# A decoder block on eight cores: two transposes of the linear-attention stage by DMA, and two PSUM banks for scores and states

### What does this kernel compute?

```python
b = cumsum(log_a) within a chunk
q_in, k_in = q * DK**-0.5 * exp(b), k * exp(-b)
k_st = k * exp(b_last - b)
attn = (q_in @ k_in.T) * causal
o = attn @ v + q_in @ state
state = exp(b_last) * state + k_st.T @ v
o = rmsnorm(o, g_gla)                     # over the 256 values of a head
y_gla = (o * silu(z_gla)) @ w_proj_gla
...
merged = sigmoid(gate_mla) * y_mla + sigmoid(gate_gla) * y_gla
out = rmsnorm(x + merged @ w_out, g_final)
```

### Which lines change?

The scaled keys (`kstT` to `kstt`, 128 x 256 bf16) and the normed values (`ogn` to `ognT`, 128 x 512 bf16) are turned by DMAs with transpose, issued by SP. TensorE's transposes of both and ScalarE's copy of the keys go. `ognT` is a new pair of SBUF buffers; `st2b` moves one step later in the list. The PSUM banks 2 and 6, which held the turned tiles, become second banks for the scores (`A`) and the state products (`ps`). Three waits for the last turned tile become waits for `v_zog`, which VectorE counts up in `st2b`.

```diff
 def order_gla():
...
-    for i in range(2 * NT + 3):
+    for i in range(2 * NT + 4):
...
-        if 0 <= i - 3 < 2 * NT:
-            out.append(("st2b", i - 3))
+        if 0 <= i - 4 < 2 * NT:
+            out.append(("st2b", i - 4))
...
+    ognT = [r3(at(o_K + 4096 + 1024 * i, BF16, 512), 4) for i in range(2)]
...
         elif st[0] == "st0":
-            B.take(("A", st[1]), 0)
-            if st[1] // 2 < NT - 1:
-                B.take(("kt", st[1]), 2)
+            B.take(("A", st[1]), (0, 2)[st[1] % 2])
         elif st[0] == "st1":
...
-                B.take(("ps", st[1]), 5)
-        elif st[0] == "st2b":
-            B.take(("ot", st[1]), 6)
+                B.take(("ps", st[1]), 5 + st[1] % 2)
...
 # sp_program
-        e.wait_ge(*drained(LAST_OT))
+        e.wait_ge(v_kmul, 16)
+        for st in GLA:
+            if st[0] == "kst":
+                u = st[1]
+                e.wait_ge(v_kst, u + 1)
+                if u >= 2:
+                    e.wait_ge(*full(("ps", u - 2)))
+                engine.dma_start(out=kstt[u % 2], in_=kstT[u % 2].rearrange("p l d -> p (l d)"), transpose=True).then_inc(d_kst[u % 2], 16)
+            elif st[0] == "st2a":
+                u = st[1]
+                e.wait_ge(*drained(("o", u)))
+                if u >= 2:
+                    e.wait_ge(v_zog, u - 1)
+                engine.dma_start(out=ognT[u % 2], in_=ogn[u % 2], transpose=True).then_inc(d_ogn[u % 2], 16)
+
+        e.wait_ge(v_zog, 2 * NT)
...
 # pe_program, st0
-                if t < NT - 1:
-                    e.wait_ge(v_kst, u + 1)
-                    b = bank_free(("kt", u))
-                    for l in range(2):
-                        mm = engine.transpose(out=bank_b(b)[:, l * 128:(l + 1) * 128], in_=kstT[u % 2][:, l, :], identity=ident_b)
-                    last_of(("kt", u), mm)
...
 # pe_program, st1
-                    evacuated(("kt", u))
+                    e.wait_ge(d_kst[u % 2], 16 * (u // 2 + 1))
...
-            elif st[0] == "st2b":
-                u = st[1]
-                evacuated(("o", u))
-                b = bank_free(st and ("ot", u))
-                for kc in range(4):
-                    mm = engine.transpose(out=bank_b(b)[:, kc * 128:(kc + 1) * 128], in_=ogn[u % 2][:, kc * 128:(kc + 1) * 128], identity=ident_b)
-                last_of(("ot", u), mm)
...
 # act_program
-            elif st[0] == "st0":
-                u = st[1]
-                if u // 2 < NT - 1:
-                    b = filled(("kt", u))
-                    if u >= 2:
-                        filled(("ps", u - 2))
-                    engine.activation(out=kstt[u % 2], in_=r3(bank_b(b)[:, 0:256], 2), func=AF.Copy).then_inc(B.drained[b], 1)
...
 # dve_program, kst
-                    filled(("kt", u - 2))
+                    e.wait_ge(d_kst[u % 2], 16 * (u // 2))
...
 # dve_program, st2a
-                    filled(("ot", u - 2))
+                    e.wait_ge(d_ogn[u % 2], 16 * (u // 2))
...
 # dve_program, st2b
-                b = filled(("ot", u))
+                e.wait_ge(d_ogn[u % 2], 16 * (u // 2 + 1))
...
-                TT(out=zsl, in0=r3(bank_b(b)[:, 0:512], 4), in1=zsl, op=ALU.mult).then_inc(B.drained[b], 1)
+                TT(out=zsl, in0=ognT[u % 2], in1=zsl, op=ALU.mult).then_inc(v_zog, 1)
```

More of the change, by code:

```diff
@@ L532, in build_program @@
     v_qmul, v_kmul = sem("v_qmul"), sem("v_kmul")
+    d_kst, d_ogn = [sem(f"d_kst{i}") for i in range(2)], [sem(f"d_ogn{i}") for i in range(2)]
+    v_zog = sem("v_zog")
     v_kst, a_sbf, a_oss, g_oms, g_ors = sem("v_kst"), sem("a_sbf"), sem("a_oss"), sem("g_oms"), sem("g_ors")
@@ L556, in build_program @@
     LAST_O = [("O", 30), ("O", 31)]
-    LAST_OT = ("ot", 2 * NT - 1)
     def sp_program(engine):
@@ L976, in pe_program @@
                 e.wait_ge(v_wg, 2 * (m // 4) + 2)
-                evacuated(LAST_OT)
+                e.wait_ge(v_zog, 2 * NT)
                 for kc in range(8):
```

### What does the profiler show before the change?

How to read it: one execution, slowest core, us unless ns; L and a number is a source line. 1 busy time by engine, 2 the same in 40 slices (tenths; PEclk the granted TensorE clock), 3 DMA queues, 4 the chain that set the end, 5 groups by cost and what they waited for, 6 DMA issues and landing times.

```text
span 770.8 us, 12506 instructions; the slowest of 8 cores (766.3 to 770.8 us)
## 1 busy us (share of the span) xinstructions
PE 724.5 (94%) x3892; PEld 354.0 (46%) x3892; DVE 392.3 (51%) x647; ACT 444.1 (58%) x798; POOL 59.9 (8%) x153
## 2 busy tenths in 40 slices
PE   3788988989999999999999999899999999999996
PEld 2534444444444444433345666444444444444442
DVE  5667554564355131366648888623222243333676
ACT  6577578888888798666667777432222111111544
POOL 4212010000000000000002332310000000000000
PEclk9999999999999999999999999999999999999999
DMA  7986080000000000600060000399020200000697
GB/s 159 228 194 117 6 133 17 4 15 1 1 15 1 1 1 1 109 1 0 1 110 2 3 1 2 65 177 211 14 55 0 55 1 0 1 1 1 197 305 261
DMA packets 12704, 47.56 MB, mean 62 GB/s; under 512 B 2513, under 2 KB 3025, under 8 KB 10594
## 3 DMA queue, kind: packets, MB, share of 16 engines
q0 software_dynamic: 3312, 19.47, 15.3%
q1 hardware_dynamic: 9330, 27.32, 11.6%
HBM read 56.28 MB, written 8.39 MB: 84 GB/s over the span
## 4 chain that ended last, share of the span: by engine, by line
PE 77%; ACT 7%; issue 6%; DMA 4%; DVE 4%; POOL 1%; ACTq 0%; DVEq 0%; SPq 0%; POOLq 0%
PE psum L984 14%; PE psum L913 9%; PE psum L897 7%; PE psum L994 7%; PE psum L979 7%; PE psum L867 6%; PE psum L885 5%; PE psum L800 5%; DMA arena<-x 4%; PE psum L973 4%; PE psum L904 2%; PE psum L763 2%; ACT arena L1096 2%; PE psum L778 1%; ACT arena L1111 1%
## 5 line engine op out<-in xcount | busy, mean ns | idle before, releaser
L1096 ACT ACTIVATE arena<-psum 128x1024 bf16<-128x1024 f32 (+1 forms) x160 | 146.1, 935 | 30.3 <-PE psum L867 16.1
L1186 ACT ACTIVATE arena<-psum 128x512 f32<-128x512 f32 x64 | 38.2, 597 | 155.3 <-PE psum L984 155.3
L984 PE MATMUL psum<-arena 128*128 128x512 bf16 x512 | 121.0, 379 | 0.0
L867 PE MATMUL psum<-arena 96*128 96x512 bf16 (+1 forms) x320 | 89.1, 347 | 2.4 <-ACT arena L1096 2.0
L913 PE MATMUL psum<-arena 128*128 128x512 bf16 x384 | 89.0, 379 | 1.3 <-ACT arena L1152 1.3
L885 PE MATMUL psum<-arena 128*128 128x512 bf16 (+1 forms) x320 | 84.7, 346 | 5.5 <-DVE arena L1374 5.5
L984 PEld LDWEIGHTS psum<-arena 128*128 128x128 bf16 x512 | 50.0, 98 | 60.7 <-issue 0.5
L800 PE MATMUL psum<-arena 128*128 128x512 bf16 x256 | 74.0, 378 | 0.8 <-ACT arena L1020 0.4
L979 PE MATMUL psum<-arena 128*128 128x512 bf16 x256 | 60.5, 379 | 0.0
L897 PE MATMUL psum<-arena 128*128 128x512 bf16 x256 | 58.2, 380 | 0.4 <-DVE arena L1311 0.4
L1479 DVE SCALAR_TENSOR_TENSOR arena<-arena,psum 128x512 bf16<-128x512 f32 x32 | 22.0, 688 | 70.8 <-ACT arena L1186 70.8
(11 more groups left out here) (153 smaller groups left out, 1049.9 us busy)
## 6 DMA issues: line engine op xcount, KB each, us to landing
arena<-x SPq DMA_DIRECT2D x32, 512.0 KB, 6.6
arena<-w_blocks POOLq DMA_DIRECT2D x16, 1024.0 KB, 11.1
out<-arena SPq DMA_DIRECT2D x15, 512.0 KB, 4.5
arena<-w_cq POOLq DMA_DIRECT2D x3, 256.0 KB, 11.1
arena<-arena SPq DMA_DIRECT2D x12, 64.0 KB, 2.3
arena<-w_uq POOLq DMA_DIRECT2D x1, 576.0 KB, 8.6
arena<-w_ckv POOLq DMA_DIRECT2D x1, 512.0 KB, 18.9
arena<-w_ukv POOLq DMA_DIRECT2D x1, 512.0 KB, 13.8
```

What stands on the lines that cost most here:

```text
L867: mm = engine.matmul(bank(b + m)[:, n0:512], lhsT=Kall[0:96, i, kt * 128:(kt + 1) * 128], rhs=Qall[0:96, i, c * 512 + n0:(c + 1) * 512], s ...
L984: mm = engine.matmul(bank(b), lhsT=wg[:, kc, cols], rhs=hT[:, kc, sl], start=(kc == 0), stop=(kc == 7))
L1096: engine.activation(out=PT[u % NPT][:, :, n0:512], in_=bank2(b)[:, :, n0:512], func=AF.Exp, scale=SCALE).then_inc(B.drained[b], 1)
L1186: engine.activation(out=yt[n % 2], in_=bank(b), func=AF.Tanh, scale=0.5).then_inc(B.drained[b], 1)
```

### What were the times without the change?

| | |
|---|---|
| profiled execution, own time | 772.32 us |
| its span, slowest core (all cores) | 770.8 us (766.3 to 770.8) |
| lowest time of the other runs | 772.51 us |
| TensorE matmul busy | 724.5 us (94%) |
| VectorE busy | 392.3 us (51%) |
| ScalarE busy | 444.1 us (58%) |
| GpSimd busy | 59.9 us (8%) |
| granted TensorE clock, by core | 0.993 to 0.998 |
| chain that ended last | TensorE 77%, ScalarE 7%, issue 6%, DMA 4%, VectorE 4% |

### What was predicted before the run?

TensorE was taken to bound the kernel in the second branch. Of 10.3 us removed, 0.25 us for each of about 28 steps, 7 us, was to come back: 766 us against the profiled 772.3 us, between 761 and 800.

### Faster or slower?

Run time went up by 0.82%.

| | before | after |
|---|---|---|
| device time, median of five runs | 772.51 us | 779.27 us |
| ratio, 95% interval | | 1.0082 (1.0058 to 1.0106) |
| profiled execution, own time | 772.32 us | 779.27 us |
| its span | 770.8 us | 777.7 us |

Runs in which one die's cores ran at a lower granted clock are left out of every ratio here, so a median can stand above what its ratio says. The change costs 0.8%, 6.3 us (0.0082 x 772).

A forecast was written before the change was run, and what follows sets the result against it.

The forecast's parts named there:

- the DMAs' latency: Between VectorE and the next reader, twice a step: estimated 3 to 4 us, fitting some 4.3 to 4.6 us allowed.
- late landings: At the stage's end weight loads can delay the last transposing DMAs; no time was counted for this.
- the look at the reader alone: At the stage's end, eight groups of projections and the first merge products don't wait for the values; no loss counted.
- The gain: Over the stage, 0.25 us for each of about 28 steps, 7 us, of 10.3 us removed from TensorE.
- the turns: TensorE's turning of scaled keys, 0.11 us, and normed values, 0.22 us a step; 10.3 us over the stage.
- the step would then fall from 2.83 to 2.5 us: In the second branch, TensorE's step loses 0.33 us and meets VectorE, whose 2.47 us of work stay.
- the estimate of TensorE's and VectorE's own work: Per step in the second branch after the change: TensorE 2.50 us, VectorE 2.47 us.
- The rival of the prediction: A step's two transposing DMAs take 3.8 us in turn; 30 steps lose 1 us each, 802 us; over 2% slower: 0.30.

### Why was the prediction wrong?

Forecast were 766 us, a gain of 6; measured were 779.27, a loss of 6.3 us (ratio 1.0082, 1.0058 to 1.0106). The time lies inside the range of 761 to 800, on the wrong side of the kernel before.

**The main cause: transposing DMAs land late beside a load of weights.** In the median a transpose landed in 2.3 to 2.4 us; beside loads of weights (1 MB each) it took up to 9.9 us. This cost time in two places: the first keys landed in 9.8 us, and TensorE stood 1.9 us; near the stage's end a transpose of values landed in 9.9 us, VectorE's norming stood 4.6 us for the buffer that it read, TensorE 5.2 us for the norming, and TensorE's granted clock fell to 0.50 meanwhile and was back at 1.00 only from 506 us on. With the three loads that fall into the stage cut to a sixteenth the changed kernel took 0.9999 of the time before (0.998 to 1.0018); with the same cut the kernel before stayed at 0.9996 (0.9984 to 1.0008). So the loads cost the changed kernel 1.0082 - 0.9999 = 0.83%, some 6.4 us, and the other nothing.

**What fell in the prediction.** It priced the DMAs' latency at 3 to 4 us, which fits into the two steps allowed, and put late landings at nothing: it said that the loads can delay the last transposes, but that what follows there, the projections and the first merge products, doesn't wait for the values. The projections don't, but the outputs ahead of them do: VectorE may not norm a unit before the DMA has read the unit two places earlier out of the same buffer, TensorE may not begin outputs before an output bank is normed, and everything behind it on TensorE waits, the projections too. The step that failed is the look at the reader alone: a transfer also holds the buffer that it reads. Of the stage's start, where two loads were still in flight and the reader itself, the state product, stood for the first keys, it said nothing. Moving the loads showed how tight this is. With the first gate load put behind GpSimd's part of the stage the last values landed in 14.4 us, VectorE stood 12.0 us, and the kernel took 1.0115 of the time before. With both gate loads after the last values no such wait was left at the stage's end, but TensorE waited 4.3 us for the gate weights in the merge and its granted clock fell there (0.57 from 521 to 525 us): 1.0105.

**The gain was smaller than forecast.** That the turns take 0.33 us of TensorE's step was right. That the step would then fall from 2.83 to 2.5 us, where TensorE meets VectorE's 2.47 us of work, was wrong by most of it: the undisturbed steps fell to 2.79, and with the few longer ones the mean of 25 steps in the stage's middle didn't fall (2.85 against 2.84). Two engines near their limit are not two limits side by side when each waits for the other in every step. Norming, outputs, state products and the state's update form a round of 2.68 us, closed by the two output banks, and every second step waits some 0.2 us more for GpSimd's part of the norming. With both turns left out and no DMA in their place the undisturbed step was the same, and the kernel took 0.9961 of the time before (0.9946 to 0.9976): 3 us is all that this arrangement could win, not 7. With a third output bank, taken from the scores, and ScalarE's squares ahead of its copy of the state, still without turns, the step fell to 2.49 us and the time to 0.9822 (0.9805 to 0.9839); the two edits were not tried apart, so what share the banks alone have is not shown. So the estimate of TensorE's and VectorE's own work held; what was missed is the round. The change gave the freed banks to scores and state products, which didn't wait for one.

**The sum.** Turns gone at no price: -0.39%, -3.0 us. DMAs in their place, loads cut: 0.9999 - 0.9961 = +0.38%, +2.9 us. Loads beside them: +6.4 us. Together +6.3. Of the 2.9 us only 1.0 us shows in the profiles of the stage on the slowest core (111.7 against 110.7 us; 110.8 to 112.3 against 110.7 to 110.8 over all cores). Where the rest lies stays open: the two intervals leave the difference uncertain by some 1.9 us, and the profiled execution with cut loads, 771.1 us, was among the fastest of ten that reached 775.3.

**What held.** Latency: 3 to 4 us were estimated and two steps allowed; issue and landing took 2.4 us, and in the middle nearly every transpose was there in time (the one that took 4.6 us wasn't). The rival of the prediction, transposes that keep SP or the DMA engines for 3.8 us a step, didn't come: SP is held 1.15 and 1.17 us, 2.3 us a step, and the DMA engines for 0.38 of the time.

### What carries over to other kernels?

A transfer that replaces work of an engine inside a pipelined loop must be priced beside the heaviest traffic that shares its DMA engines, not alone, and for every wait that it ends: its reader's, and that of whoever writes the buffer it reads. Before counting an engine's relief as time, follow one step of the loop around through its buffers; if the round is as long as the step, relief is worth only the difference, and a third buffer in the right place can be worth more than the relief itself. Moving a load out of a busy stretch is only free if its own reader is still far away.

### What did the runs show of the hardware?

- A DMA with transpose between SBUF tiles landed about as soon as a plain copy, in the median: 2.3 us for 64 KB and 2.4 for 128 KB, with 2.3 for the plain copy of 64 KB. The Trainium skill says that transpose DMAs on TRN2 are as fast as regular ones ("Advanced Engine Details and Errata", section "X-Bar Transpose (TRN2)"); these medians agree. The size hardly showed in SP's issue either, 1.15 and 1.17 us.
- Its packets are small: 62 transposes added 26,048 packets under 512 B. While such a transpose shared the engines with a load, whose packets took 0.71 us, it took four times as long (9.9 us); beside two loads 9.8 us in one place and 14.4 in another. The two that cost the changed kernel most landed 2.0 and 0.3 us behind the load.
- While TensorE stood for 5.16 us its granted clock went from 1.00 to 0.50, and it was at 1.00 again from 506 to 508 us; after waits of 0.9 us it stayed at 1.00.
